# Seven products instead of eight for three of eight k-pairs of the FFN input projections

**Trace summary.** One profiled execution on the slowest core, in us unless ns is written; L12 is line 12 of the kernel. 1 busy time (PEld: TensorE's weight loads), 2 busy tenths in 40 slices (PEclk: granted clock), 3 DMA queues, 4 the chain that ended last, 5 costly groups with the idle time before them and its releaser, 6 DMA issues.

```text
span 1877.5 us, 24029 instructions
## 1 busy us (share of the span) xinstructions
PE 1861.2 (99%) x8408; PEld 1540.0 (82%) x8408; DVE 976.0 (52%) x1132; ACT 867.8 (46%) x972; POOL 36.6 (2%) x52
## 2 busy tenths in 40 slices
PE   8999999999999999999999999999999999999998
PEld 6888888888888888888888888888888888888886
DVE  5544455455445554555478655444455454544444
ACT  6444444444434444444445445444444444434443
POOL 2000000000000000000000000000000000000000
PEclk9999999999999999999999999999999999999999
DMA  7666666666655556556645456666666666655553
GB/s 227 207 188 189 189 190 189 190 190 181 193 191 190 188 188 199 173 177 201 191 141 151 160 187 190 192 190 188 188 188 186 190 188 189 191 191 192 195 195 135
DMA packets 180563, 350.06 MB, mean 186 GB/s; under 512 B 10848, under 2 KB 11040, under 8 KB 180256
## 3 DMA queue, kind: packets, MB, share of 16 engines
q1 hardware_dynamic: 179952, 348.17, 60.1%
q0 software_dynamic: 432, 1.18, 0.2%
q10 hardware_dynamic: 128, 0.03, 0.0%
HBM read 347.24 MB, written 2.10 MB: 186 GB/s over the span
## 4 chain that ended last, share of the span: by engine, by line
PE 99%; DVE 0%; DMA 0%; ACT 0%; issue 0%; DVEq 0%; ACTq 0%
PE acc L316 95%; PE aux L345 2%; PE aux L503 1%; PE aux L454 0%; PE aux L491 0%; DMA h<-in_x_dram 0%; PE aux L489 0%; PE aux L505 0%; PE aux L493 0%; DVE w_lo L827 0%; ACT h L808 0%; DVE u_lo L847 0%; ACT u_hi L572 0%; ACT scratch L594 0%; DVE tile L1155 0%
## 5 line engine op out<-in xcount | busy, mean ns | idle before, releaser
L827 DVE TENSOR_TENSOR w_lo<-raw,w_hi 128x1024 fp32r<-128x1024 f32 x656 | 801.0, 1226 | 738.9 <-ACT w_hi L554 731.8
L554 ACT ACTIVATE w_hi<-raw 128x1024 fp32r<-128x1024 f32 x656 | 691.2, 1059 | 708.9 <-PE acc L316 706.5
L316 PE MATMUL acc<-w_hi,u_hi 128*128 128x512 f32 x1792 | 705.8, 394 | 2.4 <-DVE w_lo L827 2.4
L316 PE MATMUL acc<-w_hi,u_lo 128*128 128x512 f32 x1792 | 698.9, 390 | 0.0
L316 PE MATMUL acc<-w_lo,u_hi 128*128 128x512 f32 x1792 | 698.2, 390 | 0.0
L316 PEld LDWEIGHTS acc<-w_hi,u_lo 128*128 128x128 f32 x1792 | 336.7, 188 | 71.2
L316 PEld LDWEIGHTS acc<-w_hi,u_hi 128*128 128x128 f32 x1792 | 337.0, 188 | 70.5 <-issue 2.8
L316 PEld LDWEIGHTS acc<-w_lo,u_hi 128*128 128x128 f32 x1792 | 337.2, 188 | 67.9
L316 PE MATMUL acc<-w_hi,g_hi 128*128 128x512 f32 x704 | 274.9, 390 | 0.0
L316 PE MATMUL acc<-w_hi,g_lo 128*128 128x512 f32 x704 | 274.0, 389 | 0.0
L316 PE MATMUL acc<-w_lo,g_hi 128*128 128x512 f32 x704 | 273.9, 389 | 0.0
(11 more groups left out here) (121 smaller groups left out, 501.0 us busy)
## 6 DMA issues: line engine op xcount, KB each, us to landing
raw<-in_ffn_w_in_dram SPq DMA_DIRECT2D x352, 512.0 KB, 3.8
raw<-in_ffn_w_out_dram SPq DMA_DIRECT2D x176, 512.0 KB, 3.7
raw<-in_a_w_in_dram SPq DMA_DIRECT2D x96, 512.0 KB, 4.1
raw<-in_a_w_out_dram SPq DMA_DIRECT2D x32, 512.0 KB, 4.2
h<-in_x_dram SPq DMA_DIRECT2D x4, 512.0 KB, 8.7
final_gain<-in_final_norm_dram POOLq DMA_DIRECT2D x1, 1024.0 KB, 4.6
out_dram<-h SPq DMA_DIRECT2D x1, 1024.0 KB, 3.9
out_dram<-h SPq DMA_DIRECT2D x2, 512.0 KB, 3.1
```

Source lines behind the costliest of these rows:

```text
L316: mm = nc.tensor.matmul(acc[:, TT * (c % 2) + t, :], s[:, k, tok], w[:, ring, kk, :], start=(k == 0 and n == 0), stop=(k == GK * granules ...
L554: nc.scalar.activation(w_hi[:, n % RING], raw[:, n % RING], ACT.Copy)\
L827: nc.vector.tensor_tensor(w_lo[:, n % RING], raw[:, n % RING], w_hi[:, n % RING].bitcast(F32), ALU.subtract)\
```

**Timings so far.**

| | us |
|---|---|
| median of 3 runs | 1880.37 (1879.67 to 1880.82) |
| the profiled execution | 1879.61, its span 1877.5 |
| PE busy | 1861.2 (99%) |
| DVE busy | 976.0 (52%) |
| ACT busy | 867.8 (46%) |
| DMA, mean over the span | 186 GB/s |
| granted clock of PE | 0.999 |

**Reference program.**

```python
D_MODEL, SEQ, D_FF = 2048, 256, 5632
def swiglu_ffn(x, g, w_in, w_out):
    a, b = jnp.split(rmsnorm(x, g) @ w_in, 2, axis=-1)
    return (jax.nn.silu(a) * b) @ w_out
...
h = h + FFN_RESIDUAL_WEIGHT * swiglu_ffn(h, ffn_norm[i, 0], ffn_w_in[i, 0], ffn_w_out[i, 0])
u = rmsnorm(h, mix_norm[i])
y = mlstm_mixer(u, a_w_in[j], a_b_if[j], a_head_norm[j], a_w_out[j])
h = h + y
h = h + FFN_RESIDUAL_WEIGHT * swiglu_ffn(h, ffn_norm[i, 1], ffn_w_in[i, 1], ffn_w_out[i, 1])
return rmsnorm(h, final_norm)
```

**Modification.** Ten of the eleven chunk pairs of each FFN input projection are written anew; the first pair stays as it was. The 16 k-tiles are taken as eight pairs (k, k+8). For a k-pair, the two token halves, the two k-tiles and the two column chunks `a` and `b` form a product of 2x2 blocks. Five of the eight k-pairs stay **plain**: eight block products, of which the `b` half for the first tokens is reached through the difference of the two token halves (`d_hi`, `d_lo`). Three become **seven**: a seven-product scheme (Winograd's form of Strassen) whose left sides are sums of token and k blocks (`s_hi`, `s_lo`, made once per FFN) and whose right sides are sums of weight blocks (`mixed`, made by DVE for every such k-pair). The four results come out of seven PSUM banks (p1 to p7) by additions on DVE.

What moves with it: the loops are unrolled. A load is now a unit of 1 MB, two DMAs of 512 KB, in three `raw` buffers. A plain unit is one item of four weight blocks; a seven unit is two, a "straight" one (three blocks as loaded) and a "mixed" one (four sums). The split weights have three item buffers. The hidden values are kept as fp32 (`g32`) and split into `g_hi` and `g_lo` in the first chunk of the output projection. The gate weights are loaded and split after the first FFN's input projection. The functions of the change, cut to what is spoken of:

```diff
+UNITS = (("plain", 3), ("seven", 0), ("plain", 4), ("seven", 1), ("plain", 5), ("seven", 2),
+         ("plain", 6), ("plain", 7))
+SLOTS = 3
...
+            def plain_unit(i, group, u, k):
+                if first and group:
+                    pe.wait_ge(drained, done - 2)
...
+                for b, kk in enumerate((k, k + HALF_K)):
+                    for bank, tok in ((p2, T0), (p4, T1)):
+                        mm = product(bank, u_hi[:, kk, tok], u_lo[:, kk, tok], hi[:, b], lo[:, b],
+                                     first and b == 0, last and b == 1)
+                mm.then_inc(pair_used, 1)
+                if first and group:
+                    pe.wait_ge(drained, done)
...
+            def seven_unit(i, group, u, k):
+                pe.wait_ge(pair_low, halves(i, n) + 2)
+                product(p1, u_hi[:, k, T0], u_lo[:, k, T0], hi[:, 0], lo[:, 0], first, last)
+                product(p2, u_hi[:, k + HALF_K, T0], u_lo[:, k + HALF_K, T0], hi[:, 1], lo[:, 1],
+                        False, False).then_inc(pair_used, 1)
+                product(p3, s_hi[:, 3, k], s_lo[:, 3, k], hi[:, 2], lo[:, 2], False, False)\
+                    .then_inc(pair_used, 1)
...
+            def mix_weights(i, group, u):
+                dve.wait_ge(left_landed[unit % SLOTS], landings(i, unit))
+                dve.wait_ge(right_landed[unit % SLOTS], landings(i, unit))
+                nc.vector.tensor_tensor(mixed[:, 0:2], src[:, 0:3:2], src[:, 3:4].to_broadcast([P, 2, COLS]),
+                                        ALU.subtract).then_inc(mixed_ready, 1)
+                nc.vector.tensor_tensor(mixed[:, 2], src[:, 2], mixed[:, 0], ALU.add).then_inc(mixed_ready, 1)
+                nc.vector.tensor_tensor(mixed[:, 3], src[:, 1], mixed[:, 2], ALU.subtract)\
+                    .then_inc(mixed_ready, 1)
...
+            def drain_left(i, group):
+                dve.wait_ge(pair_used, halves(i, item(group, 7)) + 1)
+                nc.vector.tensor_tensor(tile[:, :, :], acc[:, 0:2, :], sums[:, 0:2, :], ALU.add)\
+                    .then_inc(drained, 1)
...
+            def drain_last(i, group):
+                dve.wait_ge(pair_used, halves(i, item(group, 7)) + 2)
+                dve.wait_ge(drained, DRAINS * (GROUPS * i + group) + 4)
+                nc.vector.tensor_tensor(sums[:, 2], p3, sums[:, 2], ALU.add).then_inc(drained, 1)
...
+                for b in range(BLOCKS):
+                    pe.wait_ge(hidden_low, BLOCKS * i + b + 1)
+                    run(c, g, 0, 2 * b, 2 * b + 2, GF, g_hi, g_lo)
+                    if b < 2:
+                        turn_hidden(i, NF - 1, b)
...
-            split(0, 4, 8)
+            split(0, 4, 6)
+            sum_inputs(0, HALF_K)
+            split(0, 6, 8)
             rms(0)
+            sum_inputs(HALF_K, KD)
             split(0, 8, 10)
```

More of the change, by code:

```diff
@@ L338, in turn @@
                 if ps is None:
-                    pe.wait_ge(turned_low, 2 * r + half + more * 2)
+                    pe.wait_ge(turned_low, 2 * turn_no(r) + half + more * 2)
                     ps = turn_ps
@@ L603, in silu, with free @@
                                                 scale=rstd[:, 2 * i, t:t + 1])
                 last.then_inc(silu_ready, 1)
+            def silu(i, group):
+                act.wait_ge(drained, DRAINS * (GROUPS * i + group) + 3)
+                for t in range(TT):
+                    last = nc.scalar.activation(tile[:, t, :], tile[:, t, :], ACT.Silu,
+                                                scale=rstd[:, 2 * i, t:t + 1])
+                last.then_inc(silu_ready, 1)
+            def free(i, n, half):
+                if n >= SLOTS:
+                    act.wait_ge(pair_used, halves(i, n - SLOTS) + half + 1)
+                elif n < 2:
+                    act.wait_ge(granules_used, G_FFN_OUT[i] - RING + 2 * n + half + 1)
+                else:
+                    act.wait_ge(sides_summed, 2 * i + 2)
@@ new lines, in keep_first, with high_sides @@
+            def keep_first(i, group):
+                act.wait_ge(pair_used, halves(i, item(group, 5)) + 1)
+                if group:
+                    act.wait_ge(drained, DRAINS * (GROUPS * i + group - 1) + 3)
+                nc.scalar.activation(sums[:, 0, :], p1, ACT.Copy).then_inc(first_kept, 1)
+            def high_sides(i):
+                act.wait_ge(sides_summed, 2 * i + 1)
+                nc.scalar.activation(s_hi[:, :, :, :], s_sum[:, :, :, :], ACT.Copy).then_inc(sides_high, 1)
@@ L895, in gate_hidden, with low_plain @@
+            def gate_hidden(i, group):
+                dve.wait_ge(drained, DRAINS * (GROUPS * i + group) + 5)
+                dve.wait_ge(silu_ready, SILUS[i] + group + 2)
+                for t in range(TT):
+                    last = nc.vector.scalar_tensor_tensor(
+                        out=tile[:, t, :], in0=sums[:, 2 - t, :], scalar=rstd[:, 2 * i, t:t + 1],
                         in1=tile[:, t, :], op0=ALU.mult, op1=ALU.mult)
                 last.then_inc(tile_ready, 1)
+            def low_plain(i, group, u, half):
+                n, unit = item(group, u), len(UNITS) * group + u
+                dve.wait_ge(pair_high, halves(i, n) + half + 1)
+                at = slice(2 * half, 2 * half + 2)
+                nc.vector.tensor_tensor(lo_slots[n % SLOTS][:, at], raw_slots[unit % SLOTS][:, at],
+                                        hi_slots[n % SLOTS][:, at].bitcast(F32), ALU.subtract)\
+                    .then_inc(pair_low, 1)
@@ L935, in ffn_out @@
+                split(g, 3, 4)
+                gate_hidden(i, GROUPS - 1)
+                for b in range(2, BLOCKS):
+                    low_hidden(i, b)
+                    split(g, 2 * b, 2 * b + 2)
                 for n in range(1, ND):
```

590 lines of the change are left out of this document (463 added, 127 removed).

**Effect.** Change in run time: -2.1%.

The changed kernel takes **1839.56 us** (median of 4 runs, 1839.45 to 1840.14) against 1880.35 for the kernel before in the same runs: a ratio of 0.9785, 95% interval 0.9773 to 0.9797. Forecast were 1840.7 in a range of 1839 to 1852. The profiled execution took 1839.55 us with a span of 1837.5, so the span is 40.0 us shorter and the medians lie 40.8 apart.

A forecast was written before the change was run, and what follows sets the result against it. PE's own work was taken to bound the kernel (busy 99% of the span). 40.8 us saved less 0.8 at the start and 0.3 at the output chunk gives 39.7, so 1840.7 us; range 1839 to 1852.

The forecast's parts named there:

- What PE saves, 40.8 us: FFN input projections: 9 fewer matmuls a group at 0.2268 us, a group 42.45 us, 20 groups give 40.8 us.
- DVE's price: DVE's additions and subtractions: about 151 ns + 1.05 ns an element, some 36 us of a 42.45 us group.
- the rival of instructions that don't overlap: At group ends DVE overlaps nothing, drain_last is 0.22 us late, 18 times, 4 us: 1844.7 us; chance 0.04.
- The walk through a group's end: From PE finishing u7's left half (zero): drain_left 0.65 us to spare, drain_last 0.38, no stall in steady groups.
- the 0.14 read at the kernel's start: Handover from DVE to PE, taken as 0.14 us (9.60 to 9.74).
- The sum: Whole kernel: 40.8 - 0.8 - 0.3 = 39.7 us saved; execution 1839.9, median 0.76 above it: 1840.7 us.
- the unseen instructions: DVE's new instructions at group ends (broadcast operand, PSUM of two banks), in no row, priced as plain subtractions.
- the first rival: PE waits at each of 18 inner group ends, 0.20 to 0.65 us: 1844 to 1852 us; chance 0.25.
- Second rival: Next u1's raw weights land late at inner group ends; from 7.1 us on each us costs 18; chance 0.10.
- Fourth rival: The change doesn't remove the work: new products stepping 5% slower than 0.2268 us lose the gain; chance 0.05.
- The first FFN's start, 0.8 us: Second sum of inputs delays granule 8's low part to 36.9 us, wanted by PE at 36.23: 0.8 us lost.
- The first output chunk, 0.3 us: Output projection's first chunk: gate_hidden seen at 8.25, PE's transposes there at 8.16; 0.15 us, twice: 0.3 us.

The follow-up runs named there:

- the plain kernel: The changed kernel with all eight k-pairs of each group plain again, no mixes, three drains instead of five: 1880.83 us.
- the run with three waits: The changed kernel with DVE waiting for its own instruction before at three places of each inner group end, no work added: 1844.92 us.
- the fastest kernel: The changed kernel with four seven k-pairs, ACT's hidden-block copy behind the third unit's high parts, and the second input sum behind granules 8 and 9: 1831.28 us.
- the kernel before it: The changed kernel with four instead of three of the eight k-pairs in seven products, without the two moves: 1835.17 us.

**Why the prediction was right.**

By its steps:

- **What PE saves, 40.8 us: right.** The group is 42.45 us, and the plain kernel is slower by 40.8. Nothing else gained: unrolling gave nothing, as said.
- **DVE's price: right.** 1218 and 692 ns, 1754 for 1536 elements and 2284 for 2048, against 1.23, 0.69, 1.76 and 2.30; 37.0 us a group against "some 36". The overlap of 0.1 an instruction is shown by the run with three waits (0.25 us an end without any work added), and with it the rival of instructions that don't overlap is out; the rule of the Trainium skill (VectorE: DVE Perf Modes, Terms, DRAIN), that an operation waits until the pipeline of the one before is empty, is not what these runs show.
- **The walk through a group's end: right in its order, with two errors that in part cancel.** The spares were 0.65 and 0.38, the trace has 0.61 and 0.28. DVE's chain is later than walked, by 0.14 at drain_left and 0.20 at drain_last. The mix starts at -3.91 against -3.9; the 0.14 lost on the way to drain_left are two handovers: PE to ACT took 0.28 there (taken: 0.20), ACT to DVE 0.11 (taken: 0.04). A dependent step of DVE took 0.10 in place of 0.04, which is the rest at drain_last. Against that, PE goes on 0.05 after a drain's end in place of the 0.14 read at the kernel's start. The sum needed none of the 0.28 us; had the unseen instructions been 0.3 dearer in all, the first rival would have come true.
- **First rival, PE waits at every end: did not happen, but its mechanism is real.** 0.38 us more on DVE brought it about, at 0.25 us an end.
- **Second rival, a raw unit late: did not happen; its price was about right.** The loads landed after 4.5 us (median), 3.8 before, and the mix waited for none in the steady groups. Where a kernel with two buffers brought it about, an average delay of 1.66 us cost 28.2, near 17 for each microsecond.
- **Fourth rival: no.** The step stayed 0.2268.
- **The first FFN's start, 0.8 us: right in place and cause, 0.67 in size.** The low part was seen at 37.04, as summed up (37.0). PE wanted it at 36.48 and not at 36.23, since this execution was 0.24 later at granule 6 already, so the gap was 0.56; the restart, which the prediction did not have, added 0.11 with its first step.
- **The first output chunk, 0.3 us: wrong, it cost nothing.** DVE's `gate_hidden` ended 8.1 after zero, as walked, but PE's transposes stood at 8.16 and went on in step (488.63 to 488.86 is one step). The term that failed is again the 0.14 for DVE to PE: with 0.05 the result is seen at 8.13. This is 0.03 us from a stop, so that it cost nothing is close to luck:

```profile
488.63 0.39 PE L426 MATMUL acc<-w_hi,g_lo 128*128 128x512 f32 x1
488.86 0.63 PE L483 MATMUL aux<-ident,tile 128*128 128x128 f32 x4
```

- **The sum.** Spans: 39.7 forecast, 40.0 measured. The forecast of 1840.7 was 1.1 over the median: 0.3 by this output chunk, and 0.8 because the profiled execution of before lay 0.76 under its median, which was carried over, while that of after lies on it. So the miss of 1.1 us is two small terms and no step of the mechanism.

**What to carry to other kernels.**

Where an in-order engine feeds the one that sets the time, walk its queue through the tightest turn of the loop and compare ends with needs to a tenth of a microsecond; its average share of busy time tells little. Here the same 1.2 us cost nothing in the middle of a group and 20.75 us at its end. When such an engine lags, look first for the instruction in a helper's queue that waits for something else ahead of what is needed, as ACT's copy did: moving it gave back the 4.3 us of lateness without taking away any work.

**What the runs showed of the hardware.**

- PE pays for each stop beyond the wait itself: the first matmul after one lasts 0.50 us in place of 0.39 and the next starts 0.33 to 0.34 after it in place of 0.227, some 0.11 us, whether the stop was 0.10 or 0.63; with the next ten steps it is some 0.14.
- A wait of DVE for its own instruction before costs 0.12 to 0.13 us (starts 1.26 apart in place of 1.13), 0.09 of it the overlap of the two.
- Where PE stands waiting for a drain, it starts 0.05 to 0.06 us after the drain's end (189.75 to 189.80, 190.46 to 190.52).
- In the fastest kernel PE waited 1.86 us for a low part in the first group, and behind that the granted clock fell to 0.50, the 1.2 GHz level, for 3 us; with the waits of 1.05 and 0.86 us in the kernel before it, it did not. The stretches around it (clock is the third number from the end):

```profile
66.00:70.70 4.70, 2.90 (x15) 2.18 (x13) 4.60 (x6) 2.68 (x3) 0.00 (x0) 1.00 0.25 96
70.70:71.40 0.70, 0.63 (x2) 0.59 (x3) 0.70 (x2) 0.70 (x2) 0.00 (x0) 0.82 0.00 0
71.40:74.40 3.00, 3.00 (x8) 2.34 (x8) 3.00 (x4) 1.11 (x2) 0.00 (x0) 0.50 0.84 261
74.40:78.00 3.60, 3.60 (x19) 2.94 (x18) 3.53 (x5) 1.60 (x2) 0.00 (x0) 0.98 0.59 182
```

  The matmuls between 71.11 and 74.48 us step 0.38 and then 0.43 in place of 0.227: eight steps, 1.6 us lost on top of the wait, for a transfer that the first mix waited for. Whether a shorter wait there would win these back was not tried.
